# Filling a ring slot in two halves while its old contents are still half in use, with two output projections walked in two halves of their contraction

## The diff under test

Loads of some of the first 12 expert units are cut into two transfers of 1 MB, one for each half of the slot, each issued when that half is free; a slot filled so counts 32 instead of 16 on its semaphore. In the first layer this is so for units 1, 2 and 10: the second half of unit 2 waits for the new step SEED, the first halves of 1 and 10 for the new step H1, and their other halves for the end of the output projection as before. In the second layer it is so for units 6, 7, 9 and 10. To free halves of the weight slots there, `out_proj` of heads 2 and 3 runs k = 0, 1 for all eight output tiles, then k = 2, 3 for all eight; the transposes of head 3 (`turn`), which stood after the fourth tile, now stand between the two passes. The semaphore of a bank of the residual is raised in the second pass. The number of matmuls is the same.

```diff
@@ -303,6 +303,7 @@
         odd_here = [sem(f"odd_slot{s}_loaded") for s in range(RING)]
         moe_used = [sem(f"moe{l}_units_used") for l in range(2)]
         odd_used = sem("odd_units_used")
+        half_projected = {hp: sem(f"odd_out{hp}_first_half_used") for hp in (RH - 2, RH - 1)}
         first_here = [sem(f"odd_first_quarter{n}_loaded") for n in range(4)]
         even_high, even_low = sem("even_high_parts"), sem("even_low_parts")
         odd_high, odd_low = sem("odd_high_parts"), sem("odd_low_parts")
@@ -351,7 +352,7 @@
                     "dve": drains[1] + ["exl0", "exl1", "mix0:rs"], "pe": transposed}
 
         N = {e: norm_steps(e) for e in ("mix0", "ffn0", "mix1", "ffn1", "fin")}
-        ATT_FILL = {0: ["KF1"], 2: ["VF0"], 3: ["CU"], 4: ["CT", "VF1"], 11: ["U0"]}
+        ATT_FILL = {0: ["KF1"], 2: ["VF0"], 3: ["CU"], 4: ["CT", "VF1"], 8: ["SEED"], 11: ["U0"], 15: ["H1"]}
         att_pe = ["S0", "S1"]
         for a in range(16):
             att_pe += ATT_FILL.get(a, []) + [f"T{a}"]
@@ -421,6 +422,8 @@
         def moe_slot(l, u):
             return MOE_SLOTS[l][u % RING]
 
+        HALVED = ((6, 4, 0), (2, 3, 8, 5))
+
         def slot_loads(u):
             return len(range(u % RING, MOE_UNITS, RING))
 
@@ -509,6 +512,13 @@
                     sp.dma_start(ring[s][:, 0:UNIT // 2], v[:, 0:UNIT // 2]).then_inc(moe_here[l][s], 16)
                     sp.dma_start(ring[s][:, UNIT // 2:], v[:, UNIT // 2:]).then_inc(M[l]["last_half_here"], 16)
 
+            def load_first_half(l, u, half):
+                s = moe_slot(l, u)
+                assert s in HALVED[l] and u < RING
+                v = (gate_v, up_v, down_v)[u % 3][l * EXPERTS + u // 3]
+                part_ = slice(half * UNIT // 2, (half + 1) * UNIT // 2)
+                sp.dma_start(ring[s][:, part_], v[:, part_]).then_inc(moe_here[l][s], 16)
+
             def rest_of_experts(l):
 
 
@@ -528,10 +538,14 @@
                 return n
 
             load_expert_part(0, 11)
-            for u, step in ((3, "KF1"), (5, "VF1"), (6, "VF1"), (4, "S7"), (7, "O3"), (8, "U0"), (9, "U0"), (0, "O7"),
-                            (1, "OUT0:3"), (2, "OUT0:3"), (10, "OUT0:3")):
+            for u, step in ((3, "KF1"), (5, "VF1"), (6, "VF1"), (4, "S7"), ((2, 1), "SEED"), (7, "O3"), (8, "U0"), (9, "U0"),
+                            ((1, 0), "H1"), ((10, 0), "H1"), (0, "O7"),
+                            ((1, 1), "OUT0:3"), ((2, 0), "OUT0:3"), ((10, 1), "OUT0:3")):
                 sp.wait_ge(pe_s, PE.at(step))
-                load_expert_part(0, u)
+                if isinstance(u, tuple):
+                    load_first_half(0, *u)
+                else:
+                    load_expert_part(0, u)
             sp.wait_ge(pe_s, PE.at("lg0"))
             load_router(1)
             n0 = rest_of_experts(0)
@@ -568,10 +582,20 @@
 
                 sp.wait_ge(odd_used, 2 + j - 3)
                 load_odd(j)
-            for u, used in zip(range(4, RING - 1), (13, 14, 15, 15, 15, 16, 16)):
+            for u, used in ((4, 13), (5, 14)):
 
                 sp.wait_ge(odd_used, 2 + used)
                 load_expert_part(1, u)
+            for pair, hp, used in (((6, 7), RH - 2, 15), ((9, 10), RH - 1, 16)):
+
+                sp.wait_ge(half_projected[hp], 1)
+                for u in pair:
+                    load_first_half(1, u, 0)
+                sp.wait_ge(odd_used, 2 + used)
+                for u in pair:
+                    load_first_half(1, u, 1)
+                if used == 15:
+                    load_expert_part(1, 8)
             sp.wait_ge(pe_s, PE.at("raw"))
             load_expert_part(1, RING - 1)
             n1 = rest_of_experts(1)
@@ -831,8 +855,10 @@
             def seed(b):
                 for j in (2 * b, 2 * b + 1):
                     for c in range(TC):
-                        nc.tensor.matmul(turned_total[j][:, tok(c)], x[:, c, j * P:(j + 1) * P], ident, is_transpose=True,
-                                         start=(j == 2 * b and c == 0), stop=False, skip_group_check=True)
+                        last = nc.tensor.matmul(turned_total[j][:, tok(c)], x[:, c, j * P:(j + 1) * P], ident,
+                                                is_transpose=True, start=(j == 2 * b and c == 0), stop=False,
+                                                skip_group_check=True)
+                return last
 
             def even_out(u, b, k):
 
@@ -897,7 +923,7 @@
                     even_out(0, 2, 1)
                 if a == 8:
                     pe.wait_ge(dve_s, V.at("VF1"))
-                    seed(0)
+                    seed(0).then_inc(pe_s, PE.done("SEED"))
                     even_out(0, 0, 0)
                     even_out(0, 3, 1)
                 if a == 9:
@@ -918,7 +944,9 @@
                     even_out(1, 2 * (a - 12) + 1, 0)
                 if a == 14 or a == 15:
                     even_out(1, 2 * (a - 14), 1)
-                    even_out(1, 2 * (a - 14) + 1, 1)
+                    last = even_out(1, 2 * (a - 14) + 1, 1)
+                    if a == 15:
+                        last.then_inc(pe_s, PE.done("H1"))
 
             for a in range(2):
                 scores(a)
@@ -1009,7 +1037,9 @@
                         def here(idx):
 
                             u = i * BODY_UNITS + idx
-                            pe.wait_ge(moe_here[l][moe_slot(l, u)], r * (16 * slot_loads(u)) + 16 * (u // RING + 1))
+                            halves = 16 if moe_slot(l, u) in HALVED[l] else 0
+                            pe.wait_ge(moe_here[l][moe_slot(l, u)],
+                                       r * (16 * slot_loads(u)) + (16 * (u // RING + 1) + halves))
 
                         def combine(quad, experts_=4, chunks=range(TC)):
 
@@ -1239,15 +1269,21 @@
                 hi, lo, quarter = parts("wo", hp)
                 y_ = (yh_last, yl_last) if hp == RH - 1 else (yh, yl)
                 pe.wait_ge(O["yT_done"], (2 * hp + 2))
-                for j in range(DC):
-                    if j == 4 and between:
+                parts_ = ((0, 1, 2, 3),) if hp < RH - 2 else ((0, 1), (2, 3))
+                for ks in parts_:
+                    if between and ks[0]:
                         between(hp + 1)
-                    cols = slice(j * P, (j + 1) * P)
-                    last = split_project(turned_total[j], lambda k: (hi[:, k, cols], lo[:, k, cols]),
-                                         lambda k: (y_[0][:, k, :], y_[1][:, k, :]), quarter, 4,
-                                         n=4, first=False, last_one=False, passed=(j == 0))
-                    if j % 2:
-                        last.then_inc(O[f"out{j // 2}"], 1)
+                    for j in range(DC):
+                        cols = slice(j * P, (j + 1) * P)
+                        last = split_project(turned_total[j],
+                                             lambda k: (hi[:, ks[k], cols], lo[:, ks[k], cols]),
+                                             lambda k: (y_[0][:, ks[k], :], y_[1][:, ks[k], :]),
+                                             lambda k: quarter(ks[k]), len(ks), n=len(ks), first=False, last_one=False,
+                                             passed=(j == 0 and ks[0] == 0))
+                        if j % 2 and ks[-1] == 3:
+                            last.then_inc(O[f"out{j // 2}"], 1)
+                    if ks[-1] < 3:
+                        last.then_inc(half_projected[hp], 1)
 
             first_qk()
             token_major("v", 0, row_squares)
```

## The program it belongs to

```python
for layer in range(DEPTH):                 # DEPTH = 2
    if layer % 2 == 0:                     # attention, 16 heads
        x = x + even_mixer(rmsnorm(x, ln_mix_e[i]), ...)
    else:                                  # retention, 4 heads of 512 values
        x = x + odd_mixer(rmsnorm(x, ln_mix_o[i]), w_in_o[i], w_out_o[i])
    x = x + hier_moe(rmsnorm(x, ln_ffn[layer]), ...)
return rmsnorm(x, ln_f)

# odd_mixer ends in   (o * silu(g)) @ w_out          # [256, 2048] @ [2048, 1024]
# one expert:         hid = silu(xb @ w_gate[e]) * (xb @ w_up[e]);  hid @ w_down[e]
```

## Where the time went without the edit

| | before |
|---|---|
| time, median of 3 runs | 1234.27 us (1233.92 to 1235.28) |
| profiled execution | 1234.66 us, span 1232.9 us |
| TensorE matmul busy | 943.2 us (77%) |
| VectorE / ScalarE / GpSimd busy | 333.6 / 278.6 / 42.7 us |
| loads | 456.45 MB, mean 370 GB/s |
| chain that ended last | PE 49%, DMA 35% |

### One profiled run, no edit

How to read it: one execution, slowest core, us unless ns; L and a number is a source line. 1 busy time by engine, 2 the same in 40 slices (tenths; PEclk the granted TensorE clock), 3 DMA queues, 4 the chain that set the end, 5 groups by cost and what they waited for, 6 DMA issues and landing times.

```text
span 1232.9 us, 29216 instructions
## 1 busy us (share of the span) xinstructions
PE 943.2 (77%) x13270; PEld 740.4 (60%) x13270; DVE 333.6 (27%) x713; ACT 278.6 (23%) x545; POOL 42.7 (3%) x63
## 2 busy tenths in 40 slices
PE   9999878757576666668999999968857576657665
PEld 7878757545454454546798888946644344435443
DVE  3666312201111111113764654312201110111112
ACT  5654411100000000003645445511100000000002
POOL 0043100000000000000100000100000000000000
PEclk9999889978897988798999999989978888978778
DMA  9647899999999999999964544999999999999995
GB/s 326 248 189 289 313 428 424 427 426 426 427 426 426 427 426 425 427 425 423 413 234 155 197 145 144 414 426 425 426 425 429 424 428 427 426 426 425 427 427 240
DMA packets 41021, 456.45 MB, mean 370 GB/s; under 512 B 5056, under 2 KB 6720, under 8 KB 14528
## 3 DMA queue, kind: packets, MB, share of 16 engines
q1 hardware_dynamic: 40752, 454.55, 88.7%
q10 hardware_dynamic: 144, 0.02, 0.0%
HBM read 453.50 MB, written 1.05 MB: 369 GB/s over the span
## 4 chain that ended last, share of the span: by engine, by line
PE 49%; DMA 35%; another core or an unknown queue 7%; DVE 4%; issue 2%; SPq 2%; ACT 1%; POOL 1%; DVEq 0%; PEldq 0%; ACTq 0%; POOLq 0%
DMA ring<-in_w_up 16%; PE wk L1101 12%; DMA ring<-in_w_down 8%; DMA ring<-in_w_gate 7%; PE wk L1134 7%; PE wk L658 3%; PE wk L662 3%; PE wk L661 3%; PE wk L1085 3%; DMA ring<-in_units_o 2%; PE total L658 2%; PE total L662 2%; PE total L661 2%; PE wk L645 1%
## 5 line engine op out<-in xcount | busy, mean ns | idle before, releaser
L1101 PE MATMUL wk<-ring,xg 128*32 128x128 f32 x8192 | 298.8, 308 | 153.7 <-DMA ring<-in_w_up 75.4
L1101 PEld LDWEIGHTS wk<-ring,xg 128*32 128x32 f32 x8192 | 257.6, 124 | 203.1 <-DMA ring<-in_w_gate 89.0
L1134 PE MATMUL wk<-ring,hidT 128*32 128x256 f32 x2048 | 156.1, 455 | 109.5 <-DMA ring<-in_w_down 80.3
L1134 PEld LDWEIGHTS wk<-ring,hidT 128*32 128x32 f32 x2048 | 70.9, 126 | 178.3 <-issue 155.5
L1897 DVE TENSOR_TENSOR hid<-wk,act_g 128x128 f32<-128x128 f32 x64 | 24.0, 375 | 415.2 <-ACT act_g L1473 415.2
L1473 ACT ACTIVATE act_g<-wk 128x128 f32<-128x128 f32 x64 | 17.8, 278 | 444.5 <-PE wk L1101 444.5
L1487 ACT ACTIVATE ye<-wk 32x256 f32<-32x256 f32 x124 | 46.3, 373 | 275.1 <-PE wk L1134 274.3
L1911 DVE COPY ye<-wk 32x256 f32<-32x256 f32 x124 | 52.6, 424 | 200.2 <-PE wk L1134 199.4
L1648 DVE TENSOR_TENSOR slot_parts<-ring,slot_parts 128x1024 fp32r<-128x1024 f32 (+1 forms) x82 | 98.2, 1246 | 26.0 <-ACT slot_parts L1320 25.8
L1320 ACT ACTIVATE slot_parts<-ring 128x1024 fp32r<-128x1024 f32 (+1 forms) x82 | 83.0, 1071 | 35.7 <-PE wk L658 18.7
L1085 PEld LDWEIGHTS wk<-sel,scaled_rows 128*128 128x128 f32 x512 | 61.4, 199 | 11.6 <-issue 9.2
(11 more groups left out here) (301 smaller groups left out, 1162.0 us busy)
## 6 DMA issues: line engine op xcount, KB each, us to landing
ring<-in_w_gate SPq DMA_DIRECT2D x64, 2048.0 KB, 49.8
ring<-in_w_up SPq DMA_DIRECT2D x64, 2048.0 KB, 49.7
ring<-in_w_down SPq DMA_DIRECT2D x62, 2048.0 KB, 50.0
ring<-in_units_o SPq DMA_DIRECT2D x11, 2048.0 KB, 8.6
ring<-in_w_out_o SPq DMA_DIRECT2D x4, 2048.0 KB, 7.6
ring<-in_w_in_e SPq DMA_DIRECT2D x3, 2048.0 KB, 16.5
ring<-in_w_out_e SPq DMA_DIRECT2D x2, 2048.0 KB, 12.3
ring<-in_w_down SPq DMA_DIRECT2D x4, 1024.0 KB, 48.5
```

The lines of the kernel that those rows point to most:

```text
L1101: last = nc.tensor.matmul(wk[0][32 * j:32 * j + 32, part * P:(part + 1) * P], xe[:, k, :], w_[:, k, j * P:(j + 1) * P], start=(k == 0), st ...
L1134: last = nc.tensor.matmul(wk[3][32 * j:32 * j + 32, 0:256], hidT[:, k, :], wd[:, k, j * 256:(j + 1) * 256], start=(k == 0), stop=(k == 3))
```

## Expected

It took both expert stages as bound by gapless transfers at 427 GB/s that begin with unit 12. No gain in the first layer, at most 0.1 us from the second layer's pause and +1.8 us before unit 12 gave 1236.0 us, range 1233.8 to 1237.8.

## On the chip

The kernel needs nearly the same time, 0.23% more.

| | before | after |
|---|---|---|
| median | 1235.28 us (11 runs, 1232.33 to 1235.81) | 1237.23 us (11 runs, 1235.98 to 1240.05) |
| ratio | | 1.0023, 95% interval 1.0015 to 1.0031 |
| profiled execution, span | 1234.66 us, 1232.9 us | 1236.36 us, 1234.6 us |

The kernel became slower, by 0.15 to 0.31% (1.9 to 3.8 us, about 2.8). The ratio is estimated from all runs; the two medians lie 1.95 us apart, the two means 3.0 us.

What follows compares the result with a forecast made beforehand.

Steps and rivals of the forecast that it cites:

- filling the ring earlier: First layer, loads before unit 12: the ring was full in time, so earlier filling only lengthens the pause; gain none.
- the 4.9 us of free transfer time: Second layer, 760 to 770 us: two first halves use it, but it becomes a pause, worth 0.1 us at most.
- the way to the first gate matmul: Second layer, output products to unit 12: this path moves the end; its delay of 1.8 us stays to the end.
- The delay of the sum of squares: Second layer, ScalarE: 1.96 us per bank against one every 1.44 us, so 1.6 us behind, up to 2.0.
- +1.8 us: Second layer: squares, their sum, router, first gate and unit 12 all move back by this, kept to the end.
- within 0.2%: Whole kernel: time within 0.2% of the kernel before, chance 0.63, against faster 0.09 and slower 0.28.
- a clock lowered by the longer wait: Before the router: TensorE's longer wait also lowers its clock, one way to 1238 us; slower had chance 0.28.

## Review

### Why the prediction named the right cause and too small a loss

The main cause of the slower time is the order of the last two output products: with the contraction walked in two halves, the four banks of the residual are complete 1.44 us apart instead of 2.88, and ScalarE, which spends 2.27 us on the first bank and 1.85 us on each of the next two (squares, wait for VectorE's copy, raw copy), falls behind by 0.83, 0.41 and 0.40 us, 1.64 in all. The sum of squares ends 4.36 us instead of 2.72 us after the last output product, and TensorE waits 1.40 us for it in the router. With the order alone changed, and no half load, the kernel took 1237.04 us beside 1234.45 of the kernel before (ratio 1.0020, 1.0011 to 1.0030); with the whole change but the squares of all banks taken ahead of the raw copies, 1233.88 beside 1234.45 (0.9996, 0.9987 to 1.0004).

Point by point:

- That filling the ring earlier is worth nothing in the first layer was right. With the half loads of the first layer alone the ratio was 0.9997. The transfers only pause earlier (74 GB/s at 140 to 145 us), for unit 12 waits for the first gate matmul.
- That the 4.9 us of free transfer time in the second layer become a pause was right. Even with the delay of the squares taken away by taking all squares first, the kernel was no faster than before, and the transfers paused ahead of unit 12 (263 GB/s in the window 790 to 800 us, where the kernel before had 429).
- That the way to the first gate matmul sets the end was right. The time from the issue of unit 12 to the store of the output was 429.7 us before and 429.9 after, and 429.1 to 430.1 in all eight profiles: a delay before unit 12 goes into the result one to one.
- The delay of the sum of squares was forecast as 1.6 to 2.0 us, from ScalarE needing 1.96 us for a bank that comes every 1.44, and measured 1.64.
- The step that failed is the sum, "+1.8 us": it held the delay of the squares alone and put the growth of the router behind them at nothing, and so made "within 0.2%" the likeliest outcome (0.63). In the trace the time from the end of the sum of squares to unit 12 grew from 15.37 to 16.73 us, so 1.64 + 1.36 = 3.0 us were lost, which lies in the measured 1.9 to 3.8 us. Most of the growth lies in the small matmuls right behind the wait, which ran at the lower clock: from the first of them to the sixteen of 128 columns it took 2.58 us for 1.41. The prediction had named a clock lowered by the longer wait, with 1238 us, as the way to a clearly slower end; a longer stretch at the lower clock is what the profile shows, and that the wait brings it about is likely, but not shown by an experiment (below).
- That the median, 1237.23 us, lies inside the stated 1233.8 to 1237.8 us says little about the sum. The forecast, 1236.0, was counted from three runs of the kernel before with a median of 1234.27 us, and over eleven runs it was 1235.28. The two medians lie 1.95 us apart, close to the forecast, but all runs together give about 2.8. That the kernel is slower is clear of the noise; on which side of 0.2% it lies is not (0.15 to 0.31%).

The clock can be read in the windows of 2 us (TensorE's granted clock is the third number from the end; 0.50 is 1.2 GHz, 1.00 is 2.4). The kernel after:

```profile
782.00:784.00 2.00, 0.60 (x5) 0.49 (x4) 0.09 (x1) 0.60 (x1) 1.49 (x2) 0.80 1.02 430
784.00:786.00 2.00, 2.00 (x12) 2.00 (x12) 0.17 (x1) 0.26 (x1) 0.00 (x0) 0.50 1.00 422
786.00:788.00 2.00, 2.00 (x11) 2.00 (x12) 1.35 (x9) 0.31 (x1) 0.00 (x0) 0.50 1.03 430
788.00:790.00 2.00, 2.00 (x10) 1.73 (x9) 1.79 (x11) 2.00 (x3) 0.00 (x0) 0.50 0.59 246
790.00:792.00 2.00, 2.00 (x20) 2.00 (x19) 0.70 (x4) 1.98 (x3) 0.00 (x0) 0.99 0.03 12
```

The kernel before:

```profile
782.00:784.00 2.00, 2.00 (x20) 2.00 (x20) 0.00 (x0) 0.57 (x1) 1.35 (x2) 1.00 0.94 401
784.00:786.00 2.00, 2.00 (x15) 2.00 (x15) 0.86 (x5) 0.26 (x1) 0.00 (x0) 0.70 1.05 451
786.00:788.00 2.00, 2.00 (x11) 1.73 (x10) 1.76 (x13) 1.55 (x2) 0.00 (x0) 0.50 1.05 451
788.00:790.00 2.00, 2.00 (x19) 2.00 (x18) 1.40 (x7) 2.00 (x3) 0.00 (x0) 0.94 0.96 406
```

A figure between the two levels is a mean over the window, so it tells when the clock changed. After, it fell at about 783.2 us (0.80 in 782 to 784), while TensorE, busy for 0.60 of these 2.00 us, waited for the sum, and came back at 790.0. Before, it fell at about 784.8 us (0.70 in 784 to 786), though the records show TensorE busy from 780.88 on, and came back at 788.2. Counted from the router's first matmul (779.39 and 780.88) it fell at the same point, after 3.8 and 3.9 us; what differs is that it then stayed low twice as long. The Trainium skill, page "TensorE: Matmul & The Clock Gate", Part 1, lists two states of this clock, 1.2 GHz when idle and 2.4 GHz when busy; the trace agrees on the levels (0.50 and 1.00), but before the change the fall at 784.8 us came without idle time in the records.

Whether the longer low stretch belongs to the change is not settled by an experiment. In the three profiles of the second layer with the wait of 1.40 us (twice the changed kernel, once the new order alone) the router behind the sum took 16.6 to 17.0 us; in the five without it, 15.4 us four times and 17.0 once (the half loads of the first layer alone). So it comes without the wait too. It can also stay away where there is a wait: in the first layer, whose router is the same code, TensorE waits 1.5 us for the sum of squares in all eight profiles, and the time from the sum to unit 12 was 15.2 us in three of them and 16.3 to 16.9 in five. The kernel after had the short stretch there, with these rows of TensorE:

```profile
132.96 0.61 PE L698 MATMUL wk<-small,squares 128*128 128x1 f32 x4 [1.50 <-POOL squares L653]
133.43 1.06 PE L986 MATMUL wk<-small,xnT 128*128 128x36 f32 x8
```

The kernel before had the long one:

```profile
133.58 1.01 PE L674 MATMUL wk<-small,squares 128*128 128x1 f32 x4 [1.50 <-POOL squares L629]
134.45 1.90 PE L958 MATMUL wk<-small,xnT 128*128 128x36 f32 x8
```

The sixteen stretches (two layers, eight profiles) sort by when the clock fell, counted from the router's first matmul and read in windows of 0.2 us. With a wait it stayed low for long where it fell after 3.0 to 4.7 us (eight times) and for short where it fell after 5.8 to 6.0 us (three times). Without one, it stayed low for long where it fell after 3.0 us (once) and for short after 3.9 to 4.2 us (four times). So of the stretches whose fall lay between 3.5 and 4.7 us, the seven with a wait were all long and the four without all short. This was sorted after the fact, and four of the seven are of the first layer. The times point the same way: the changed kernel lost at least 1.9 us over its eleven runs, more than the 1.64 us of the delay, and taking the squares first gave all of it back. No run kept TensorE at work through the wait.

### What to carry to other kernels

Walking a contraction in halves over all output tiles, so that weights come free earlier, makes all outputs complete late and close together: compare the new spacing of the outputs with what the engine behind needs for one. An earlier load is worth something only if the next stage's stream waits for that load; here the stream waits for the first use of the ring (unit 12 needs a slot that the first gate matmul frees), and whatever delays that use goes into the time in full. When a consumer is behind, look for what it does between two pieces on the critical path: moving four raw copies behind four squares took the whole loss away.

### What the runs showed of the hardware

The granted clock fell to 0.50 in the router even where TensorE showed next to no idle time in the records: before, at 784 to 786 us (0.70), after a gap of 0.30 us and matmuls of 36 columns and 1 column. The same code of the first layer's router, behind a wait of 1.5 us in every profile, took 15.2 us from the sum of squares to unit 12 in three profiles and 16.3 to 16.9 in five, and the changed kernel alone had both (15.2 and 16.9). A difference of 1.5 us between two single profiles of this kernel says nothing until the clock of the stretch has been read.
